# Mixture-of-experts decoder step on one core: the experts gather residual rows, the norm's factor travels in the slot tables, and the blocks end without a GpSimd drain

**Profile.** The page is one execution under the profiler, slowest core; times in us unless marked ns, Lnnn a source line. Parts: engine busy times, 40 slices in busy tenths (PEclk is TensorE's granted clock), DMA queues, the critical chain, the costliest instruction groups (busy, mean ns, idle before and its releaser), DMA issues. The chain is left out here.

```text
span 1184.0 us, 16123 instructions
## 1 busy us (share of the span) xinstructions
PE 1032.5 (87%) x5989; PEld 576.3 (49%) x5989; DVE 440.0 (37%) x1213; ACT 239.7 (20%) x542; POOL 298.8 (25%) x262
## 2 busy tenths in 40 slices
PE   6998999988999999998999499999787777777775
PEld 3644443444777777332555355544444343444442
DVE  3635878786565574322334211111111011101220
ACT  2111212211444545301033201111100110011101
POOL 1033312441554434001000012322212221222111
PEclk9999999999999999998999789999999999999998
DMA  6232022107476444898391899999999999999991
GB/s 201 91 111 81 1 99 98 54 37 236 141 242 209 133 134 156 303 325 298 135 420 65 319 345 398 397 396 391 407 407 401 398 402 404 400 398 401 406 389 52
DMA packets 82465, 304.27 MB, mean 257 GB/s; under 512 B 23138, under 2 KB 27362, under 8 KB 70226
## 3 DMA queue, kind: packets, MB, share of 16 engines
q1 hardware_dynamic: 64658, 273.47, 60.6%
q0 software_dynamic: 9824, 16.98, 5.0%
q10 hardware_dynamic: 7904, 12.78, 3.0%
HBM read 290.09 MB, written 29.72 MB: 270 GB/s over the span
## 5 line engine op out<-in xcount | busy, mean ns | idle before, releaser
L383 PE MATMUL p_z<-k_w,k_xT 128*128 128x512 f32 (+2 forms) x528 | 212.3, 556 | 3.5 <-DVE p_t L584 3.4
L383 PEld LDWEIGHTS p_z<-k_w,k_xT 128*128 128x128 f32 (+1 forms) x528 | 93.1, 191 | 107.4 <-issue 106.7
L842 PE MATMUL a_G<-k_xT,k_w 128*128 128x260 f32 x512 | 127.3, 393 | 0.0
L2007 DVE TENSOR_TENSOR e_hid<-e_hid,e_G 128x256 f32<-128x256 f32 x32 | 13.5, 421 | 270.4 <-ACT e_hid L1920 263.2
L1925 ACT ACTIVATE e_y<-e_Y,x_share 64x512 f32<-64x512 f32 x64 | 43.7, 684 | 313.3 <-PE e_Y L1810 304.4
L842 PEld LDWEIGHTS a_G<-k_xT,k_w 128*128 128x128 f32 x512 | 93.2, 192 | 26.7 <-issue 13.8
L937 POOL TENSOR_TENSOR k_x<-k_x 128x512 f32<-128x512 f32 x64 | 80.5, 1272 | 89.6 <-DVE k_side L1003 66.0
L2048 POOL DMA_INDIRECT out_y_p<-e_y,x_table x32 | 45.1, 1408 | 202.8 <-ACT e_y L1925 144.1
L152 POOL DMA_INDIRECT k_rows<-token_rows,x_table x32 | 31.4, 981 | 179.1 <-PE e_TX L1790 169.6
L2012 DVE TENSOR_TENSOR e_hid<-e_hid,e_U 128x256 f32<-128x256 f32 x32 | 13.5, 421 | 126.1 <-PE e_U L1796 126.1
L1213 PE MATMUL g_ring<-k_oT,k_w 128*128 128x512 f32 x128 | 59.9, 614 | 0.0
(11 more groups left out here) (354 smaller groups left out, 1492.1 us busy)
## 6 DMA issues: line engine op xcount, KB each, us to landing
k_w<-in_w_in SPq DMA_DIRECT2D x11, 2048.0 KB, 8.5
k_xT<-in_w_down SPq DMA_DIRECT2D x11, 2048.0 KB
x_page<-in_w_down SPq DMA_DIRECT2D x10, 2048.0 KB
x_w_out<-in_w_down SPq DMA_DIRECT2D x10, 2048.0 KB
k_w<-in_w_gate SPq DMA_DIRECT2D x8, 2048.0 KB
k_w<-in_w_up SPq DMA_DIRECT2D x8, 2048.0 KB
k_oT<-in_w_gate SPq DMA_DIRECT2D x8, 2048.0 KB
k_side<-in_w_up SPq DMA_DIRECT2D x8, 2048.0 KB, 44.7
```

The costliest lines, as they stand in the source:

```text
L383: last = nc.tensor.matmul(z[u % 3][0:p, 0:WIDTH[k]], s.xT[:, j, 128 * i:128 * i + p], s.w[:, c % 2, j, 0:WIDTH[k]], start=j == 0, stop=j = ...
L842: last = nc.tensor.matmul(G[u % 2][:, 0:HT], s.w[:, q % 2, j, 128 * c:128 * c + 128], s.xT[:, j, HT * h:HT * h + HT], start=j == 0, stop=j ...
```

**Old kernel.**

| | us |
|---|---|
| median of 3 runs | 1186.04 (1186.01 to 1187.33) |
| the profiled execution | 1185.78 |
| its span, from the first to the last record | 1184.0 |
| outside the span | 1.78 |
| PE / DVE / POOL / ACT busy, share of the span | 87% / 37% / 25% / 20% |
| read from DRAM | 290 MB |

**Task.**

```python
def hier_moe(x, g_ffn, w_group, w_router, w_gate, w_up, w_down):
    h = rmsnorm(x, g_ffn).reshape(b * t, d)       # x * rsqrt(mean(x*x) + EPS) * g_ffn
    # top-1 group of 4, then top-2 experts of its 8; combine[e, n] is the share of expert e in token n
    ...
    def add_expert(acc, params):
        wg, wu, wd, c = params
        act = jax.nn.silu(h @ wg) * (h @ wu)
        return acc + (act @ wd) * c[:, None], None
    ...
x = x + hier_moe(x)          # D_MODEL 1024, D_EXPERT 512, 520 tokens, all float32
```

**Modification.** The rows that go to `token_rows` are the residual rows themselves, without factor and in the natural column order. So `scale(i)` and its buffer `hn` go; the row store (`store_rows`) stands directly behind `square(i)`, ahead of the tile's store to `y_p`, and for the last tile even ahead of `square`, as soon as DVE has finished the tile. The transposes of the experts now read every eighth column. The norm's factor goes into the slot tables as a third column group (`Wk` has `x=3`, `s.share` holds two numbers per slot), DVE makes it with one more instruction per tile, and the experts apply it as a scale of the sigmoid and in the two products, which become scalar_tensor_tensor instructions. `rs` lives in `s.rs`, is cleared once, and POOL waits for that. SP waits for the last `square` too before it loads over `s.x`. All four blocks are opened with `no_gpsimd_drain=True`.

```diff
-        block = ctx.enter_context(nc.Block())
+        block = ctx.enter_context(nc.Block(no_gpsimd_drain=True))
...
             sp.wait_ge(s.x_stored, 16 * TILES)
+            sp.wait_ge(x_sq, TILES)
             load_expert(sp, io, s, FIRST, 0)
...
+            pool.wait_ge(rs_clear, 1)
             for a, i in enumerate(OUT_TILES):
...
-                    last = nc.tensor.matmul(TBw, at(k), Wk[0:p, 1, k, :], start=False, stop=k == 1, skip_group_check=True)
+                    last = nc.tensor.matmul(TBw, at(k), Wk[0:p, 1:3, k, :], start=False, stop=k == 1, skip_group_check=True)
...
                 if i != OUT_TILES[-1]:
-                    store_x(i)
-
-            def scale(i):
-
-                a, p = order(i), ROWS[i]
-                act.wait_ge(rms, a + 1)
-                if a:
-                    act.wait_ge(s.h_stored, 16 * a)
-                nc.scalar.activation(hn[0:p, :].rearrange("t (j q) -> t j q", j=KD), s.x[0:p, i, :].rearrange("t (q j) -> t j q", j=KD), ACT.Copy,
-                                     scale=rs[0:p, i:i + 1]).then_inc(hn_ready, 1)
-                act.wait_ge(hn_ready, a + 1)
-                act.dma_start(s.rows[128 * i:128 * i + p, :], hn[0:p, :]).then_inc(s.h_stored, 16)
-                if i == OUT_TILES[-1]:
-                    store_x(i)
+                    store_rows(i)
+                store_x(i)
+
+            def store_rows(i):
+
+                act.dma_start(s.rows[128 * i:128 * i + ROWS[i], :], s.x[0:ROWS[i], i, :]).then_inc(s.h_stored, 16)
...
             copy_norm(3, 0)
+            act.wait_ge(x_done, 2 * TILES)
+            store_rows(3)
             copy_norm(3, 1)
             square(3)
-            scale(3)
             shares(3)
...
                 for k in range(2):
-                    last = v.tensor_scalar(Wk[0:p, 1, k], oh[:, k, :], wt[:, k:k + 1], None, ALU.mult)
-                last.then_inc(shares_in, 1)
+                    v.tensor_scalar(Wk[0:p, 1, k], oh[:, k, :], wt[:, k:k + 1], None, ALU.mult)
+                dve.wait_ge(rms, a + 1)
+                v.tensor_scalar(Wk[0:p, 2], oh, rs[0:p, i:i + 1], None, ALU.mult).then_inc(shares_in, 1)
...
-                last = nc.tensor.transpose(TX[:, b, :], xg[j][:, 128 * b:128 * b + 128], s.ident[0:CAP, 0:CAP])
+                last = nc.tensor.transpose(TX[:, b, :], xg[j].rearrange("s (q b) -> s b q", b=KD)[:, b, :], s.ident[0:CAP, 0:CAP])
...
-                nc.scalar.activation(sig[:], G[j][:, 0:HW], ACT.Sigmoid).then_inc(gated, 1)
+                nc.scalar.activation(sig[:], G[j][:, 0:HW], ACT.Sigmoid, scale=s.share[:, 1, e:e + 1]).then_inc(gated, 1)
...
-                v.tensor_tensor(den[:], sig[:], G[j][:, 0:HW], ALU.mult).then_inc(chain, 1)
+                v.scalar_tensor_tensor(den[:], G[j][:, 0:HW], scale, sig[:], ALU.mult, ALU.mult).then_inc(chain, 1)
...
-                v.tensor_tensor(a[:], den[:], U[j][:, 0:HW], ALU.mult).then_inc(a_ready, 1)
+                v.scalar_tensor_tensor(a[:], U[j][:, 0:HW], scale, den[:], ALU.mult, ALU.mult).then_inc(a_ready, 1)
```

More of the change, by code:

```diff
@@ L1113, in merge @@
         wr, gT = sb("wr", [128, KD, NG + NE]), sb("gT", [128, KD])
-        ms, rs = sb("ms", [128, TILES]), sb("rs", [128, TILES])
+        ms, rs = sb("ms", [128, TILES]), s.rs
         rows = s.rowbuf[:].rearrange("p n w -> p (n w)")
-        hn = rows[:, 0:D]
         hT = rows[:, D:3 * D].rearrange("p (a j q) -> p a j q", a=2, j=KD)
@@ L1741, in _ @@
             dve.wait_ge(tabled, TILES + 1)
-            v.tensor_copy(s.share[:, 0:NE], TBw)
+            v.tensor_copy(s.share[:, :, 0:NE], TBw.rearrange("p (x e) -> p x e", x=2))
 def experts(nc, io, s):
@@ L1772, in experts @@
         Bk = spare[:, 1760:1760 + M * NX].rearrange("p (m b) -> p m b", m=M)
[L1773 to L1774 removed]
+        Wk = spare[:, 1920:1920 + 3 * M * NX].rearrange("p (m x b) -> p m x b", m=M, x=3)
+        Rk = spare[:, 2400:2400 + M * 2 * CAP].rearrange("p (m c) -> p m c", m=M)
         G, U, Y = ([ps(f"{k}{n}", [128, w]) for n in range(2)] for k, w in (("G", W), ("U", W), ("Y", W)))
@@ L1925, in _ @@
                     last = nc.scalar.activation(y[j][:, W * h:W * h + W], Y[j][CAP * h:CAP * h + CAP, :], ACT.Copy,
-                                                scale=s.share[CAP * h:CAP * h + CAP, e:e + 1])
+                                                scale=s.share[CAP * h:CAP * h + CAP, 0, e:e + 1])
                 last.then_inc(y_out, 1)
@@ L1930, in step @@
                 act.wait_ge(g_done, b + NE + 1)
-                nc.scalar.activation(sig[:], G[0][:, 0:HW], ACT.Sigmoid).then_inc(gated, 1)
+                nc.scalar.activation(sig[:], G[0][:, 0:HW], ACT.Sigmoid, scale=s.share[:, 1, bass.ds(b + NE, 1)]).then_inc(gated, 1)
                 act.wait_ge(d_done, b + NE + 1)
@@ L1935, in step @@
                     last = nc.scalar.activation(y[0][:, W * h:W * h + W], Y[0][CAP * h:CAP * h + CAP, :], ACT.Copy,
-                                                scale=s.share[CAP * h:CAP * h + CAP, bass.ds(b + NE, 1)])
+                                                scale=s.share[CAP * h:CAP * h + CAP, 0, bass.ds(b + NE, 1)])
                 last.then_inc(y_out, 1)
@@ L1991, in tables_of_blocks @@
                     v.tensor_tensor(own(Wk[:, :, 0, :]), own(Bk), bcast(s.c[:, C_TOK:C_THR], NX, 2), ALU.mult)
+                for k in range(2):
+                    v.tensor_tensor(own(Wk[:, :, 2, :]), own(Bk), bcast(s.rs[:], NX, 2), ALU.mult)
                 v.tensor_tensor(Wk[:, :, 1, :], Bk, bcast(wt, NX, 2), ALU.mult).then_inc(extra_in, 1)
@@ L2000, in tables_out @@
                 link(v.scalar_tensor_tensor(s.to_s[:, NE:NBLK], TB[0:CAP, 0:NX], -1.0 - SEQ, early, ALU.add, ALU.add))
-                v.tensor_copy(s.share[:, NE:NBLK], TB[:, NX:2 * NX]).then_inc(extra_ready, 1)
+                v.tensor_copy(s.share[:, :, NE:NBLK], TB[:, NX:3 * NX].rearrange("p (x b) -> p x b", x=2)).then_inc(extra_ready, 1)
             spread(0)
@@ L2006, in _ @@
                 dve.wait_ge(gated, e + 1)
-                v.tensor_tensor(den[:], sig[:], G[j][:, 0:HW], ALU.mult).then_inc(chain, 1)
+                scale = s.share[:, 1, e:e + 1]
+                v.scalar_tensor_tensor(den[:], G[j][:, 0:HW], scale, sig[:], ALU.mult, ALU.mult).then_inc(chain, 1)
                 dve.wait_ge(chain, e + 1)
@@ L2030, in step @@
                 dve.wait_ge(gated, b + NE + 1)
-                v.tensor_tensor(den[:], sig[:], G[0][:, 0:HW], ALU.mult).then_inc(chain, 1)
+                scale = s.share[:, 1, bass.ds(b + NE, 1)]
+                v.scalar_tensor_tensor(den[:], G[0][:, 0:HW], scale, sig[:], ALU.mult, ALU.mult).then_inc(chain, 1)
                 dve.wait_ge(chain, b + NE + 1)
                 dve.wait_ge(u_done, b + NE + 1)
-                v.tensor_tensor(a[:], den[:], U[0][:, 0:HW], ALU.mult).then_inc(a_ready, 1)
+                v.scalar_tensor_tensor(a[:], U[0][:, 0:HW], scale, den[:], ALU.mult, ALU.mult).then_inc(a_ready, 1)
                 dve.wait_ge(a_turned, b + NE + 1)
@@ L2153, in step_kernel @@
         s.to_s = sb("to_s", [CAP, NBLK], I32)
-        s.share = sb("share", [128, NBLK])
+        s.share = sb("share", [128, 2, NBLK])
+        s.rs = sb("rs", [128, TILES])
         s.bankO = top.enter_context(nc.psum_tensor("x_O", [128, W], F32))
```

17 lines of the change are left out of this document (7 added, 10 removed).

**Predicted.** The DMA engines' weight stream was taken to bound the kernel, restarting with G of expert 0. Start -0.1 us (+0.4 - 0.8 + 0.3) and end -6.3 us gave -6.4 us from 1185.78: 1179.4 us, range 1177.0 to 1182.5.

**Outcome.** Run time went down by 0.53%.

| | before | after |
|---|---|---|
| median of 7 runs, us | 1187.33 (1186.01 to 1190.03) | 1181.04 (1178.54 to 1184.08) |
| ratio to before, 95% interval | | 0.9947, [0.9931, 0.9963] |
| the profiled execution, us | 1185.78 | 1178.54 |
| its span, us | 1184.0 | 1176.7 |
| outside the span, us | 1.78 | 1.84 |

The change makes the kernel 6.3 us faster at the medians, 0.53%. The single runs of either kernel spread by 4 to 6 us, so the profiled execution of after (the fastest of its seven) flatters it by 2.5 us. What follows therefore leans on distances within a profile and on ratios with their interval.

A forecast was written before the change was run, and what follows sets the result against it.

The forecast's parts named there:

- the start: Chain up to G of expert 0, where the weight stream restarts: table, gather and transpose terms were to sum to -0.1 us.
- What bounds the kernel: Expert stage: DMA engines set the pace, 16.65 us per expert; only the stream's restart and what follows its last byte matter.
- The end, -6.3 us: Last barrier: without POOL's drain the span ends at about 1177.7 in place of 1184.0 us, -6.3 us.
- the drain's time stays: Rival at the kernel's end: the drain's time is owed outside the span, so 1185.7 us, no change; chance 0.15.
- The row store: Last tile's row store: issued 5.5 us earlier, done at 666, down matrix of expert 2 out 1.7 us earlier; worth nothing alone.
- The tables, +0.4 us: Before the barrier of merge: an added DVE instruction, wider table matmul and wider copy cost +0.4 us, from 0.25 to 1.3.
- The gather, -0.8 us: First expert's gather behind the barrier: the earlier up matrix of expert 3, in smaller packets, lets it pass faster, -0.8 us.
- The bound of 4.3 us without loads: Lower bound for the first gather: 4.3 us in place of 9.1, estimated from the last output rows with no load beside.
- the rival of the short gather: Rival at the restart: the first gather meets little traffic, so at most -3.7 us more, to 1175.8 us; chance 0.03.
- The transposes, +0.3 us: First expert's eight transposes, reading with a stride of 32 bytes: +0.3 us, from 0 to +1.1; later experts have 4.1 us cover.
- Sigmoid and products at nothing: Experts: scaled sigmoid and scalar_tensor_tensor taken at no cost; at most 0.3 us behind the last expert's U.

The follow-up runs named there:

- last_drain: Kernel before, with only the last block (experts) opened without GpSimd's drain; ratio to the kernel before 0.9963 [0.9949, 0.9977].
- last_drain_2: Repeat in another series of the kernel before without the last block's GpSimd drain; ratio 0.9954 [0.9937, 0.9972], 1181.24 us.
- the probe: Kernel before, with waits and GpSimd drains added in POOL's loop and the wait alone ahead of the last drain; 1185.21 us, one run.
- late_output: Changed kernel, with the last tile's store to `y_p` moved behind the last shares and the landing of the row stores; 1188.81 us, one run.
- early gathers: First two gathers issued at the end of merge, ahead of the barrier: changed kernel 0.9914; kernel before without drains in all four blocks 0.9925.
- changed_again: The changed kernel measured once more, unaltered, beside other kernels; ratio to the kernel before 0.9944 [0.9928, 0.9959].
- half_g: Changed kernel, with half of the G products of expert 0 left out, so its output is wrong; ratio to the kernel before 0.9941 [0.9923, 0.9959].
- rows_only: Changed kernel, with GpSimd's drain back in all four blocks; ratio to the kernel before 1.0021 [1.0009, 1.0033].
- rows_only_2: Repeat of the changed kernel with GpSimd's drain back in all four blocks; ratio to the kernel before 1.0009 [0.9997, 1.0021].

**Why the prediction was right, point by point.**

The forecast was 1179.4 us, from 1177.0 to 1182.5; 1181.04 was measured. As a gain it was 6.4 us, and 6.3 were measured; most of the 1.6 us between the two times is the kernel before, whose median was 1186.04 when the forecast was made and 1187.33 beside the changed kernel. The gain is right for its reason, the drain. That the start came near its -0.1 us is luck, as the points below show.

- **What bounds the kernel**: as it was put. The stream restarts with G of expert 0 in every profile, and needs 471 to 473 us from there to U of expert 31 whatever comes before. In the changed kernel it runs dry first, as forecast. Behind expert 15 an expert takes 16.66 us after, (1160.16 - 893.62) / 16, and 16.70 us before, (1161.40 - 894.13) / 16.
- **The end, -6.3 us**: 6.1 us in the profiled execution, 6.3 us in the tails of `last_drain` and `last_drain_2`; 4.4 and 5.5 us by the two measured ratios of this edit alone. Of the 0.2 us between these tails 0.06 is shown, the slower product behind the last U. What POOL does in that time was left as unknown there; the probe gives it: 0.082 us for each of 96 DMAs. The rival "the drain's time stays" is refuted by the part outside the span. The rule of the Trainium skill ("VectorE: DVE Perf Modes", "The DRAIN you can't avoid") that the runtime's own drains follow on all engines gave that rival; whether such a drain runs here no trace shows, but no 6 us are paid for one.
- **The row store**: the step that has the store done at 666, and so the down matrix out 1.7 us earlier, failed. The rate of 0.086 MB per us beside the load was about right (0.05 to 0.09 MB per us once it moves). What the step left out is the start: it let the data flow from the issue on, but the first packet came almost 4 us later. So most of the store was left when the load ended, its landing was seen at 668.8, and nothing was won: 0.2 us later than before in its own time. Alone in its queue it was no faster (`late_output`). It cost the sum nothing, as the stream was dry anyway.
- **The tables, +0.4 us**: the barrier came 1.1 us later (672.0 against 670.9), of which 0.54 was there at the up matrix. Of the rest, 0.3 us is the added DVE instruction (0.25 us long, 0.16 us later on the matmul), the matmul (1.12 in place of 1.06 us) and the copy (0.23 in place of 0.19 us). The other 0.25 us is the ranking matmuls, 0.64 in place of 0.41 us at the half clock. That is not the change's: `last_drain`, with the old tables, has 0.64 us too. From DVE's last write of `x` to the first load behind the barrier `last_drain` takes 673.17 - 660.47 = 12.7 us and the changed kernel 13.0 us.
- **The gather, -0.8 us**: 8.86 in place of 9.12 us, -0.3, in this pair. Over all profiles the term is not there: from its issue to the transposes the first gather takes 8.7 to 9.2 us in the four profiles with the old rows and without early gathers, and 8.9 to 10.5 us in the seven with the new ones (`late_output` aside). Its premise, an earlier down matrix and so an earlier up matrix of expert 3, had failed with the row store. The bound of 4.3 us without loads was misread too: it counts from POOL's drain at 1173.2, but the last output rows were issued at 1174.41 and seen by SP at 1177.3, 2.9 us. That touches the price of the rival of the short gather alone.
- **The transposes, +0.3 us**: +0.02 us at the first expert, and +0.38 at full clock later, where the 4.1 us cover it. The rule of the Trainium skill ("SBUF — State Buffer", "Door 1: The DMA port swizzle (why `[64,N]` ≈ `[32,N]`)") is borne out in kind, by the 202 against 139 ns of a weight load, not as a doubling.
- **Sigmoid and products at nothing**: 0.474 against 0.384 us, and 0.483 against 0.422 us. Behind the last U that is 0.06 us.
- **G of expert 0** was not a term, and it gave 1.2 us: 5.38 in place of 6.60 us. The granted clock went to 1.00 at about 687 us, with the product still running. The two windows of after:

```profile
686.00:687.00 1.00, 1.00 (x8) 0.53 (x6) 0.00 (x0) 0.00 (x0) 0.00 (x0) 0.52 0.95 381
687.00:688.00 1.00, 1.00 (x12) 0.59 (x10) 0.00 (x0) 0.00 (x0) 0.00 (x0) 1.00 0.45 139
```

In another profile of the same code G took 6.37 us (`changed_again`), and with the old rows it took 5.15 us (`last_drain`), so this is no gain of the change.

Together the restart came 0.4 us earlier in the one profile, 0.9 us in its own time, where I said 0.1. It is made of +0.6 (barrier), -0.3 (gather), 0 (transposes) and -1.2 us (G), and the last, the largest, is the clock of that execution. Over the profiles without early gathers the restart stands 29.7 to 31.0 us behind the up matrix of expert 2 with the old rows (four, mean 30.3) and 30.1 to 31.5 us with the new ones (six, mean 30.8, `half_g` and `late_output` aside). `rows_only` and `rows_only_2` put the rows' part at +2.5 and +1.1 us by their ratios. So the start more likely costs half a microsecond or more than it gains 0.1; its sign is not what one profile shows.

**What to carry to other kernels.**

A stage that is bound by its transfers is moved by its restart and by its tail. Ask of every earlier step whether it moves one of the two, and otherwise leave it. Look at what follows the last byte: a drain of GpSimd behind many of its own DMAs can be dropped where a semaphore already proves that they landed, or paid earlier, where other work covers it. A small store that is meant to release a load isn't helped by an earlier issue alone: issued beside a large load, it was done only when that load was.

**What the runs showed of the hardware that I had not expected.**

- A drain of GpSimd takes 0.082 to 0.088 us for each 64-row indirect DMA that it issued since its last drain, though all had landed: 0.79, 0.53, 2.00 and 4.70 us for 9, 6, 24 and 57 of them, and 7.9 us for 96. Where GpSimd had issued none, the drain ended within 0.2 us of the engine's last instruction.
- A store whose packets are a quarter of a load's size moved nothing for its first 4 us beside the load, then 0.05 to 0.10 MB per us, and 0.3 MB in about one microsecond once the load was done: 9 us for 0.5 MB, where the same store issued at the load's end took 3.4 us.
- A stationary operand with a stride of 32 bytes costs 202 ns instead of 139 ns at full clock, and at half clock the eight transposes hardly change (1.15 against 1.13 us).
- A scale from memory for each partition costs ACT's sigmoid of 128x256 0.09 us, and scalar_tensor_tensor 0.06 us more than tensor_tensor of the same size.
